# Expert loop of a mixer-and-MoE layer: the half-sums of up folded into the transposing matmul, silu written to both halves of the partitions

**Trace summary.** How to read it: one execution, slowest core, us unless ns; L and a number is a source line. 1 busy time by engine, 2 the same in 40 slices (tenths; PEclk the granted TensorE clock), 3 DMA queues, 4 the chain that set the end, 5 groups by cost and what they waited for, 6 DMA issues and landing times.

```text
span 1890.2 us, 25618 instructions
## 1 busy us (share of the span) xinstructions
PE 1603.4 (85%) x10029; PEld 1100.8 (58%) x10030; DVE 974.6 (52%) x1498; ACT 436.6 (23%) x822; POOL 469.0 (25%) x309
## 2 busy tenths in 40 slices
PE   5899998969999997766799897894998989899890
PEld 4888644648787883544587576683444444444440
DVE  3479702573337674449749899535333333333335
ACT  2122203422102123520200100024323232322321
POOL 4213101143643312435544354603000000000002
PEclk9899999989999998768799999896999999999995
DMA  8502212001222115520136235254999999988964
GB/s 297 178 13 78 89 45 78 12 1 45 89 89 90 47 45 132 119 61 0 45 91 188 89 113 166 96 223 131 373 411 415 405 416 397 411 363 331 405 245 161
DMA packets 87153, 330.00 MB, mean 175 GB/s; under 512 B 4124, under 2 KB 29068, under 8 KB 74544
## 3 DMA queue, kind: packets, MB, share of 16 engines
q1 hardware_dynamic: 52480, 280.12, 38.2%
q0 software_dynamic: 7008, 27.76, 5.3%
q10 hardware_dynamic: 27600, 21.24, 3.7%
HBM read 311.98 MB, written 17.13 MB: 174 GB/s over the span
## 4 chain that ended last, share of the span: by engine, by line
PE 58%; DVE 20%; ACT 7%; DMA 6%; issue 5%; POOL 2%; ACTq 2%; SPq 0%; DVEq 0%; POOLq 0%
PE bank L825 25%; PE bank L1162 7%; PE bank L1145 6%; PE bank L869 4%; DVE arena L1836 4%; DMA arena<-a_scr 4%; PE bank L1123 3%; PE bank L901 3%; PE bank L888 2%; DVE arena L2014 2%; POOL arena L667 2%; DVE w_high L1465 2%; PE bank L809 1%; DVE arena L2011 1%; PE bank L1152 1%
## 5 line engine op out<-in xcount | busy, mean ns | idle before, releaser
L556 POOL TENSOR_TENSOR ring_low<-arena,w_high 128x1024 fp32r<-128x1024 f32 x104 | 263.0, 2533 | 366.7 <-DVE w_high L1465 366.6
L1145 PE MATMUL bank<-arena 128*64 128x512 f32 x1056 | 232.2, 592 | 1.3 <-ACT arena L1415 1.3
L825 PE MATMUL bank<-hT_low,w_high 128*128 128x512 f32 x576 | 227.3, 395 | 0.0
L1465 DVE CAST w_high<-arena 128x1024 fp32r<-128x1024 f32 x104 | 95.7, 926 | 137.3 <-PE bank L825 96.4
L1145 PEld LDWEIGHTS bank<-arena 128*64 128x64 f32 x1056 | 75.6, 137 | 151.8 <-issue 150.4
L825 PE MATMUL bank<-h_high,w_high 128*128 128x512 f32 x384 | 152.0, 396 | 1.5 <-DVE hT_low L1511 0.9
L825 PE MATMUL bank<-h_high,ring_low 128*128 128x512 f32 x384 | 150.4, 392 | 0.0
L1563 DVE SCALAR_TENSOR_TENSOR arena<-arena,vec 128x512 f32<-128x512 f32 (+1 forms) x156 | 133.5, 856 | 5.5
L732 POOL DMA_DIRECT2D arena<-mod_scr x1 | 0.6, 563 | 543.0 <-ACT ms L1442 543.0
L1123 PEld LDWEIGHTS bank<-arena 128*128 128x128 bf16 x3264 | 107.7, 101 | 40.8 <-issue 40.4
L1162 PE MATMUL bank<-arena 128*64 128x512 f32 x528 | 125.4, 618 | 0.0
(11 more groups left out here) (393 smaller groups left out, 2814.0 us busy)
## 6 DMA issues: line engine op xcount, KB each, us to landing
arena<-in_w_exp_gate_dram SPq DMA_DIRECT2D x32, 2048.0 KB, 11.3
arena<-in_w_exp_up_dram SPq DMA_DIRECT2D x32, 2048.0 KB, 12.9
arena<-in_w_exp_down_dram SPq DMA_DIRECT2D x32, 2048.0 KB, 10.1
arena<-in_w_in_dram SPq DMA_DIRECT2D x22, 2048.0 KB, 7.7
arena<-in_w_ada_dram SPq DMA_DIRECT2D x6, 2048.0 KB, 8.8
arena<-in_w_branch_dram SPq DMA_DIRECT2D x6, 2048.0 KB, 8.6
arena<-in_w_ada_dram ACTq DMA_DIRECT2D x24, 512.0 KB, 5.1
y_scr<-arena ACTq DMA_DIRECT2D x33, 256.0 KB, 7.9
```

The costliest lines, as they stand in the source:

```text
L556: g.tensor_tensor(raw_tile(u, ring_low), raw_tile(u), w_high[u % NHI].bitcast(f32), ALU.subtract).then_inc(w_lo, 1)
L825: ins = mm(bk(gi)[:, 0:n_tok], a[:, k, :], b, start=k + j == 0, stop=(k, j) == (KT - 1, 2))
L1145: ins = mm(bank[1 + j][at:at + BS, :], xg[:, k, :], w[:, k, :], start=k < 2, stop=k >= KT - 2)
L1465: v.tensor_copy(w_high[u % NHI], raw_tile(u)).then_inc(w_hi, 1)
```

**Starting point.**

- time, median of 3 runs: 1892.7 us (1889.82 to 1894.43)
- profiled execution, its own time: 1891.91 us
- its span: 1890.2 us
- mean granted TensorE clock: 0.934
- PE / PEld busy: 1603.4 us (85%) / 1100.8 us (58%)
- DVE / ACT / POOL busy: 974.6 us (52%) / 436.6 us (23%) / 469.0 us (25%)
- chain that ended last: PE 58%, DVE 20%, ACT 7%, DMA 6%, issue 5%

**Reference program.**

```python
weight = p_grp * jax.nn.softmax(top_v, axis=-1)      # two experts for each token
expert = grp * EXPERTS_PER_GROUP + top_i
...
padded = (counts + MOE_BLOCK - 1) // MOE_BLOCK * MOE_BLOCK
...
xb = t_pad[buf_tok].reshape(n_blocks, MOE_BLOCK, d)

def expert_block(args):
    xblk, e = args
    a = jax.nn.silu(xblk @ w_gate[e]) * (xblk @ w_up[e])
    return a @ w_down[e]

yb = lax.map(expert_block, (xb, block_expert)).reshape(cap, d)
y = jax.ops.segment_sum(yb * buf_w[:, None].astype(yb.dtype), buf_tok, num_segments=n_tok + 1)[:n_tok]
```

**Patch.** The sum of the two halves of up is no longer formed. Silu of the gate is written twice, to partitions 0 to 63 and 64 to 127; the product is taken on all 128 partitions straight from up's bank; and the matmul that transposes it has two stacked 64x64 identities (`fold`, made once ahead of the loop) as its moving operand in place of a 128x128 identity, so that it adds the halves as it transposes. ScalarE's copy and VectorE's sum of up go. The copy out of the transposing bank reads 256 adjacent columns. The ScalarE instruction ahead of the loop that sets a semaphore is a Silu in place of a Copy.

```diff
--- before.py
+++ after.py
@@ -345,7 +345,7 @@
         aT = area(38400, DE // P, BS)
         gate_low, up_low, gate_sum, gate_act = (area(28672 + DE * j, DE) for j in range(4))
         y_low = area(30720, D)
-        up_sum = area(31744, DE)
+        fold = area(31744, BS)
         rowid = area(39360, BS)
         y_sb = area(39456, D)
         piece_in = [area(at, KT, P) for at in (R0 + 15960, R0 + 16984, R0 + 18008)]
@@ -1149,7 +1149,7 @@
                         last_of(gather(blk + 1, 0, range(4)), gather_mm)
                         pe.wait_ge(a_ok, blk + 1)
                         for f in range(DE // P):
-                            ins = tr(bank[6][:, P * f:P * f + P], act_tok[:, P * f:P * f + P], ident[:, :])
+                            ins = mm(bank[6][:, BS * f:BS * f + BS], act_tok[:, P * f:P * f + P], fold, start=True, stop=True)
                         last_of(ins, a_tr)
                         last_of(gather(blk + 1, 1, range(4, 8)), gather_mm)
                         pe.wait_ge(aT_ok, blk + 1)
@@ -1417,7 +1417,7 @@
 
             for half in range(2):
                 take_gathered(0, half)
-            A(ms[:, 4:8], ms[:, 4:8], ACT.Copy).then_inc(y_out, 16)
+            A(ms[:, 4:8], ms[:, 4:8], ACT.Silu).then_inc(y_out, 16)
             with act.Fori(0, NE // 2, 1) as ep:
                 for par in range(2):
                     first = act.value_load(table[0:1, bass.ds(2 * ep + par, 1)], min_val=0, max_val=MAXB)
@@ -1426,9 +1426,8 @@
                         act.wait_ge(gate_mm, blk + 1)
                         A(gate_low[0:BS, :], bank[1][BS:2 * BS, :], ACT.Copy).then_inc(gate_lo, 1)
                         act.wait_ge(gate_ok, blk + 1)
-                        A(gate_act[0:BS, :], gate_sum[0:BS, :], ACT.Silu).then_inc(sg_ok, 1)
-                        act.wait_ge(up_mm, blk + 1)
-                        A(up_low[0:BS, :], bank[2][BS:2 * BS, :], ACT.Copy).then_inc(up_lo, 1)
+                        for odd in range(2):
+                            A(gate_act[BS * odd:BS * odd + BS, :], gate_sum[0:BS, :], ACT.Silu).then_inc(sg_ok, 1)
                         for half in range(2):
                             take_gathered(blk + 1, half)
                         act.wait_ge(y_mm, blk + 1)
@@ -1974,7 +1973,8 @@
                 link(v.tensor_tensor(member[j], member[j], row, ALU.mult))
                 link(v.tensor_reduce(idxf[:, j::2], member[j], X, ALU.add))
             v.tensor_copy(idx[:, :], idxf).then_inc(idx_ok, 1)
-            v.memset(act_tok, 0.0).then_inc(y_ok2, 2)
+            link(v.tensor_tensor(fold, ident[:, 0:BS], ident[:, BS:2 * BS], ALU.add))
+            v.memset(den[:, :], 0.0).then_inc(y_ok2, 2)
 
 
             def match_rows(n):
@@ -2007,15 +2007,13 @@
                         match_rows(blk + 2)
                         dve.wait_ge(gate_lo, blk + 1)
                         v.tensor_tensor(gate_sum[0:BS, :], bank[1][0:BS, :], gate_low[0:BS, :], ALU.add).then_inc(gate_ok, 1)
-                        dve.wait_ge(up_lo, blk + 1)
-                        v.tensor_tensor(up_sum[0:BS, :], bank[2][0:BS, :], up_low[0:BS, :], ALU.add).then_inc(up_ok, 1)
-                        dve.wait_ge(up_ok, blk + 1)
-                        dve.wait_ge(sg_ok, blk + 1)
-                        v.tensor_tensor(act_tok[0:BS, :].rearrange("s (f p) -> s p f", p=P),
-                                        up_sum[0:BS, :].rearrange("s (p f) -> s p f", p=P),
-                                        gate_act[0:BS, :].rearrange("s (p f) -> s p f", p=P), ALU.mult).then_inc(a_ok, 1)
+                        dve.wait_ge(up_mm, blk + 1)
+                        dve.wait_ge(sg_ok, blk * 2 + 2)
+                        v.tensor_tensor(act_tok.rearrange("s (f p) -> s p f", p=P),
+                                        bank[2][:, :].rearrange("s (p f) -> s p f", p=P),
+                                        gate_act.rearrange("s (p f) -> s p f", p=P), ALU.mult).then_inc(a_ok, 1)
                         dve.wait_ge(a_tr, blk + 1)
-                        v.tensor_copy(aT, bank[6].rearrange("p (f s) -> p f s", s=P)[:, :, 0:BS]).then_inc(aT_ok, 1)
+                        v.tensor_copy(aT.rearrange("p f s -> p (f s)"), bank[6][:, 0:DE // P * BS]).then_inc(aT_ok, 1)
                         dve.wait_ge(gather_mm, blk * 2 + 4)
                         fill_onehot(blk + 2)
                         for half in range(2):
```

**Estimate beforehand.** TensorE was taken to pace the expert loop, with weight transfers close behind. About 58 us saved on TensorE less 15 us of waits for weights made 43 us net: 1849 us, range 1832 to 1873.

**After the run.** New time over old: 0.9774, so faster.

| | before | after |
|---|---|---|
| time, median of 4 runs each | 1892.55 us | 1849.64 us (1848.17 to 1850.7) |
| span of the profiled execution | 1890.2 us | 1847.1 us |

The ratio is 0.9774 (95% interval 0.9757 to 0.9791): 42.9 us faster.

The account below looks back on a forecast made before the run.

Parts of the forecast that it names:

- The waits: TensorE's idle time after the gather in each expert-loop block, 52.9 us in all: short waits vanish, most of long ones go.
- The table loads: Two loads of 1.28 us in every second block should go; if they stay, some 20 us of gain left, 1872 us.
- The transposing matmuls: In each block of the expert loop they stream half the columns: 0.2 us less of 0.66 us, 33 times, 7 us.
- The transfers: Weights at 15.2 to 15.7 us an expert: TensorE's lead ends after 13 to 17 experts, then waits, 15 us in all.
- The clock: Risk in the expert loop: gains become waits for weights, interrupted TensorE gets a lower clock, about 1900 us; slower given 0.02.

Follow-up runs that it names:

- the kernel with halved transfers: The kernel after with the weight loads inside the loop cut to half of each weight; 1860.06 us, ratio 0.9827 to the kernel before.

**Why the prediction was right, and which of its terms missed.**

**The main cause.** The loop was paced by TensorE, which stood idle in each block until silu and the product of gate and up were ready. Putting silu's table in place ahead of the loop removes two table loads of 1283 ns from every second block, and that alone takes the kernel from 1893.3 to 1861.5 us, three quarters of the gain. Shortening the chain by folding the sum of up into the transposing matmul takes the remaining 12 us, to 1849.6 us. Alone, with the table loads left in, the folded sum gave 21.6 us. The two gains taken alone make 53.4 us, 10.5 more than both together. The waits for the product are not what overlaps: the table alone took 21.7 us off them, the folded sum alone 28.6, and both 55.5. But the waits for weights, 7.5 us, appear only with both, and time lost to a lower clock (below) can be saved only once. How much of it the folded sum alone saves in its median execution was not seen, since its one profile is of the longest of five.

**The waits (right).** It was predicted that one multiply behind the up matmuls fits under the gather of 1.57 us, and that the waits for the product vanish, 51 us in the sum. TensorE's time from the start of the first gather (the matmuls that fetch half of the next block's tokens) to the transposition fell from 105.8 to 50.3 us over 33 blocks, 55.5 us; 3.8 us of it are still wait. This remainder, 0.1 to 0.5 us in 16 blocks, sits in blocks where ScalarE comes late to gate's copy (4.67 to 5.16 us behind the start of the gate matmuls, in place of about 4.45), held in the one of them that was followed back by its loop control and its reads of the loop bounds and not by another engine.

**The table loads (right).** That they leave the loop was put as likely, and the price of their staying as 20 us or so. With the loads left in and all else changed the kernel took 1871.7 us, 22 us more. The Trainium skill, "ScalarE: Activation LUTs", section "What ACT_TABLE_LOAD costs", gives about 1283 ns for the load itself, and the trace agrees (1283 ns mean); it adds a drain of about 1380 ns to each switch, which this trace does not show: the Copy behind a load starts 0.01 us after it, and ScalarE's idle time ahead of that line is 3.43 us with a load (kernel before) and 3.46 us without (kernel after, same place).

**The transposing matmuls (wrong, in sign).** The prediction took 0.2 us off a block, 7 us in all, because half the columns stream. Measured, a block's four matmuls take 0.92 to 0.94 us up to the next gather in place of 0.50: 14.0 us more over the loop. The step counted columns and overlooked what kind of matmul it is. The profile of the kernel before had it: in this loop every ordinary f32 matmul has two records (32 for the 16 of gate and up), while the four transpositions had four. Four ordinary matmuls on the product are eight records, each with a weight load of 128x128 that the profile gives at 192 ns against 140 ns for a transposition's; eight short ones cost more than four long ones. With plain transpositions put back (the odd half of up left out) the four took 15.8 us over the loop, in place of 30.7. Whether the doubled records or the longer weight loads make the difference was not separated.

**The transfers (right in kind, the waits half as large).** It was predicted that TensorE uses up its lead in weights after 13 to 17 experts and then waits 1.3 to 1.8 us for each, 15 us in all. The first wait came at the 17th block, and each was 1.0 us (the first 0.5): 7.5 us in 8 blocks, until the expert with two blocks let the transfers catch up. The rate was right: blocks that wait come every 15.28 us, and 6.29 MB of weights and 0.26 MB of output in 15.28 us are 429 GB/s, as the windows show. But TensorE's own block was 14.4 us on average and not 14.0, by the longer transposing matmuls, so it met the limit later and less. With the plain transposition the block was 14.0 us as forecast, and there were 12 waits of 1.4 us from the 13th block on, 17.2 us against the forecast 15. The Trainium skill, "DMA: Bandwidth & Descriptors", section "Where 436 GB/s comes from", puts the ceiling of the 16 ports at 435.2 GB/s, and the 427 to 430 GB/s held here for 400 us lie just under it. The same section has transfers between HBM and SBUF bound at about 358 GB/s; in this run of one core they went faster.

**The clock (missing from the sum).** In the kernel before, six times in the loop a wait of over 2.3 us was followed by a lower granted clock, and the second gather and the down matmuls together lost about 1.5 us each time, 8.9 us in all. The sum had no such term: it took a block as 15 to 16.5 us, where these six took about 18, and the prediction named a lower clock only as a risk of the change. In the kernel after there is no such stretch. With the table loads alone removed, which leaves no wait for the product above 1.15 us, there is none either, while in the profiled execution of the kernel with the folded sum and the table loads left in, with waits of about 2 us, there were six. That the long waits bring the drop is what these four loops agree on; not each long wait has one (6 of 15 in each of the two kernels that have them), and what decides which was not found.

**How the total came out.** Forecast: 58 us from the waits and the transposing matmuls, less 15 us of waits for weights, 43 us. Measured in the loop: 55.5 us from the waits and 8.9 us from the clock, less 14.0 us for the transposing matmuls and 7.5 us for weights, 42.9 us (42.8 us by the unrounded sums). The total agrees because a term of the wrong sign, 21 us off, was offset by three others: waits for weights that were 7.5 us too dear, a clock term of 9 us that was left out, and waits for the product that gave 4.5 us more than the 51 us put in. The main mechanism was right; that the time came out within 1 us was luck.

**What to carry to other kernels.**

Look at where a function's table is loaded before rewriting the arithmetic around it: one activation of silu ahead of the loop, so that loop entry and the end of the loop body have the same table, was worth 32 us here, more than the restructured chain. Price a matmul by its records in the profile and not by its columns: a transposition replaced by an ordinary f32 matmul doubled the records and cost 0.43 us a block. And when the transfers already run at 416 of 429 GB/s, a faster compute engine is worth only the lead in buffers that it can still use up; here 14.9 us saved on TensorE made the loop 5.4 us shorter.

**What the runs showed of the hardware that was not expected.**

- A wait of 2.0 to 2.9 us on TensorE was followed by a stretch at a lower granted clock in 6 of 15 cases, in each of two kernels (means of 0.72 and 0.77 over 7 us in one of them), about 1.5 us lost each; none followed the waits of 1.4 us or less inside the loop.
- ScalarE's register load of a loop bound takes 0.27 to 0.28 us at best, yet up to 1.43 us in the kernel with halved transfers, where the two loads lie on the chain that feeds TensorE: its waits for the product grew by 20.9 us and its loop by 13.6. What delays them stays open.
- DMA shares of 0.98 to 1.01 at 398 to 421 GB/s looked like a full load before the change. After it the same transfers moved 427 to 430 GB/s, and a load of gate's weights took 17.1 us from issue to landing in place of 11.3 us, so that more of them were under way at a time; that this made the rate is an inference and was not tested.
